# A delta-rule scan in two overlapping phases, with products for the inverse and for its transpose

### Which function is being tuned?

```
kk = kk / max(sqrt(sum(kk * kk)), 1e-12)
kb = bk * (1 + (a - 1) * b_k_a)
for d, w_lo in enumerate(split(bw_lo, 2)):               # two directions
    decay = exp(-0.606531 * sigmoid(b_w0[d] + tanh(w_lo) @ b_w_up[d]))
    def step(s, (r, w, k, v, kk, a)):
        s_kk = einsum('bhvk,bhk->bhv', s, kk)
        s = s * w - s_kk x (kk * a) + v x k              # x: outer product
        return s, einsum('bhvk,bhk->bhv', s, r)
```

### What does the change do?

In `stage_rwkv_in` the constant of the decay moves into the exps of the next stage, the backward scan runs over reversed tokens, the exclusive sums and the turning round go, and kk and a times kk get their signs there.

In `stage_rwkv` the loop runs over eleven slots s. In slot s phase one (grams and inversion) works on step n = s and phase two (state and y) on step b = s - 1; pri, gb, gk, vt, MT and dend have two copies. On TensorE the phases are interleaved by hand: grams with b of n, first state product of b, grams with k of n, U of b, then `wb` of level 1, the state and y products of b, `xb` of level 1, and the other levels. Levels take the masked blocks with predicated copies instead of masking et anew: `tri` is masked once. At levels 2 to 4 TensorE makes a second product `mtb` for the transpose, which VectorE takes by a predicated copy into MT; level 1 still transposes. ScalarE copies gb's and gk's third blocks, vt, Z and U. The factors of the next step are made after levels 3 and 4. The store no longer has a wait of its own within the scan. The diff, cut to its core (`...` for what is left out):

```diff
-                lv.done(V.tensor_tensor(kk[:, j, :], kk[:, j, :], tmp[:, 1, :], ALU.mult))
+                lv.done(V.scalar_tensor_tensor(kk[:, j, :], kk[:, j, :], -1.0, tmp[:, 1, :], ALU.mult, ALU.mult))
...
-                for d in range(2):
-                    lv.done(V.tensor_scalar(ld[:, d, j, :], ld[:, d, j, :], -DECAY, None, ALU.mult))
-                    lv.done(V.tensor_tensor_scan(cum[:, d, j, :], rst, ld[:, d, j, :], 0.0, ALU.mult, ALU.add))
...
-                lv.done(V.tensor_copy(tmp[:, 0, 0:10].unsqueeze(2), end))
-                lv.done(V.tensor_tensor(cum[:, 1, j, :], ld[:, 1, j, :], cum[:, 1, j, :], ALU.subtract))
-                lv.done(V.tensor_tensor(c64(cum), c64(cum), tmp[:, 0, 0:10].unsqueeze(2).to_broadcast([P, 10, R64]), ALU.add))
-                for d in range(2):
-                    lv.done(V.tensor_tensor(ld[:, d, j, :], cum[:, d, j, :], ld[:, d, j, :], ALU.subtract))
+                lv.done(V.scalar_tensor_tensor(av[:, j, :], av[:, j, :], -1.0, kk[:, j, :], ALU.mult, ALU.mult))
+                V.tensor_tensor_scan(cum[:, 0, j, :], rst, ld[:, 0, j, :], 0.0, ALU.mult, ALU.add)
+                lv.done(V.tensor_tensor_scan(cum[:, 1, j, ::-1], rst, ld[:, 1, j, ::-1], 0.0, ALU.mult, ALU.add))
...
         def act(act):
...
+            for s in range(NS + 1):
+                if s < NS:
+                    for d in range(2):
+                        act.wait_ge(gd_s[d], 2 * s + 1)
...
+                        A.activation(pairs_of(gb[s % 2][:, d, :, R64:]), block(d, 2), ACT.Copy)
+                        A.activation(pairs_of(vt[s % 2][:, d]), vblock(d), ACT.Copy).then_inc(ga_s[d], 1)
+                if s:
+                    for d in range(2):
+                        act.wait_ge(sq_s[d], 3 * s - 2)
+                        A.activation(Z[:, d], wb[d], ACT.Copy).then_inc(zc_s[d], 1)
+                if s < NS:
+                    for d in range(2):
+                        act.wait_ge(gd_s[d], 2 * s + 2)
+                        A.activation(pairs_of(gk[s % 2][:, d, :, 2 * R64:]), block(d, 2), ACT.Copy).then_inc(ga_s[d], 1)
+                if s:
+                    for d in range(2):
+                        act.wait_ge(sq_s[d], 3 * s - 1)
+                        A.activation(U[:, d], xb[d], ACT.Copy).then_inc(zc_s[d], 1)
...
         def pe(pe):
...
+                for l in range(1, 6 if n < NS else 2):
+                    for d in range(2) if n < NS else ():
+                        pe.wait_ge(lc_s[d], 10 * n + max(2 * l - 2, 1))
+                        products(wb[d], tri[:, d], M[:, d]).then_inc(lw_s[d], 1)
...
+                    if l == 1 and b >= 0:
+                        for d in range(2):
+                            pe.wait_ge(zc_s[d], 2 * b + 2)
+                            ... (80 records a direction: new state sb_, then yb_)
+                            mm.then_inc(sq_s[d], 1)
+                    for d in range(2) if n < NS else ():
+                        pe.wait_ge(wc_s[d], 5 * n + l)
+                        pe.wait_ge(lc_s[d], 10 * n + 2 * l - 1)
+                        if l < 5:
+                            products(xb[d], MT[p][:, d], W[:, d]).then_inc(lw_s[d], 1)
+                        else:
+                            products(xtb[d], W[:, d], MT[p][:, d]).then_inc(lw_s[d], 1)
+                    for d in range(2) if n < NS and 1 < l < 5 else ():
+                        if l == 2 and b >= 0:
+                            pe.wait_ge(ys_s[d], b + 1)
+                        products(mtb[d], W[:, d], MT[p][:, d]).then_inc(tw_s[d], 1)
...
         def dve(dve):
...
+                for l in range(1, 6):
+                    for d in range(2):
+                        dve.wait_ge(lw_s[d], 10 * n + 2 * l)
+                        if l < 5:
+                            V.copy_predicated(M[:, d], heads(lvl[:, 1 - d, l, :]).bitcast(INT), xb[d]).then_inc(lc_s[d], 1)
+                        if l == 1:
+                            dve.wait_ge(lc_s[d], 10 * n + 2 * l)
+                            V.transpose(flat(MT[p][:, d]), flat(M[:, d])).then_inc(lc_s[d], 1)
+                        elif l == 5:
+                            V.copy_predicated(MT[p][:, d], heads(lvl[:, d, l, :]).bitcast(INT), xtb[d]).then_inc(lc_s[d], 1)
+                    for d in range(2) if 1 < l < 5 else ():
+                        dve.wait_ge(tw_s[d], 3 * n + l - 1)
+                        V.copy_predicated(MT[p][:, d], heads(lvl[:, d, l, :]).bitcast(INT), mtb[d]).then_inc(lc_s[d], 1)
+                    if l == 1 and b >= 0:
+                        for d in range(2):
+                            state(b, d)
+                    if l in (3, 4) and n + 1 < NS:
+                        factors(n + 1, l - 3)
```

More of the change, by code:

```diff
@@ L1136, in stage_head_norm, with stage_rwkv_in @@
         return pe, act, dve, fetches
-    def stage_rwkv_in(pb, kk, av, ld, cum):
+    def stage_rwkv_in(pb, kk, av, cum):
+        ld = take(2, 4, T)
         wup, aup = take(512), take(512)
@@ L1230, in dve, with stage_rwkv @@
+                V.tensor_tensor_scan(cum[:, 0, j, :], rst, ld[:, 0, j, :], 0.0, ALU.mult, ALU.add)
+                lv.done(V.tensor_tensor_scan(cum[:, 1, j, ::-1], rst, ld[:, 1, j, ::-1], 0.0, ALU.mult, ALU.add))
             add(dve, 1)
         return pe, act, dve, fetches
-    def stage_rwkv(pb, kk, av, ex, cum, y, out_s):
-        pri = take(2, 4, 3 * R64)
+    def stage_rwkv(pb, kk, av, cum, y, out_s):
+        e12 = take(2, 4, R64 + 1)
+        e3 = rstd[:, 0:512].rearrange("p (d j t) -> p d j t", d=2, j=4)
+        pri = [take(2, 4, 3 * R64) for _ in range(2)]
@@ L1257, in stage_rwkv @@
[L1257 to L1261, removed]
+        tri = take(2, 4, R64)
+        gb = [take(2, 4, 2 * R64) for _ in range(2)]
+        gk = [take(2, 4, 3 * R64) for _ in range(2)]
+        vt = [take(2, 4, R64) for _ in range(2)]
+        M, W = take(2, 4, R64), take(2, 4, R64)
@@ new lines, in stage_rwkv @@
+        MT = [take(2, 4, R64) for _ in range(2)]
+        S = take(2, 4, R64)
+        dend = [take(2, 4) for _ in range(2)]
+        d4 = lambda v: v.rearrange("p (d j t) -> p d j t", d=2, j=4)
+        Z, U = d4(pb[:, 12, 0:512]), d4(pb[:, 14, 0:512])
+        sin = gk[1][:, :, :, 0:R64]
+        sav = rwkv_saved
+        two = lambda name: [sem(f"rw_{name}_{d}") for d in "fb"]
+        tw_s = two("level_turned")
+        ex_s, x_s, g_s, gd_s, ga_s, lc_s, lw_s, wc_s, mi_s, sq_s, zc_s, ss_s, ys_s = (two(k) for k in (
+            "exp", "factors", "grams", "grams_masked", "grams_copied", "level_taken", "level", "w_copied", "unit_set",
+            "state_products", "state_copies", "state", "y_taken"))
@@ L1265, in stage_rwkv @@
         steps = [(8, 9)] + [(9, 8)] + [(k, 7 - k) for k in range(8)]
+        NS = len(steps)
+        states = lambda n: n + (1 if n >= 2 else 0)
         def gcol(d, j):
@@ L1270, in vcol, with products @@
             return bank[:, 4 * d + j // 2, 384 + (j % 2) * 64:384 + (j % 2) * 64 + 64]
-        wb = [bank[:, 4 * d + 2, 0:256].rearrange("p (j t) -> p j t", j=4) for d in range(2)]
-        xb = [bank[:, 4 * d + 3, :].rearrange("p (m j t) -> p m j t", m=2, j=4) for d in range(2)]
-        def products(out, lhs, rhs):
+        quarter = lambda v: v.rearrange("p (j t) -> p j t", j=4)
+        wb = [quarter(bank[:, 4 * d + 2, 0:256]) for d in range(2)]
+        xb = [quarter(bank[:, 4 * d + 3, 0:256]) for d in range(2)]
+        xtb = [quarter(bank[:, 4 * d + 3, 256:512]) for d in range(2)]
+        mtb = [quarter(bank[:, 4 * d, 0:256]) for d in range(2)]
+        sb_, yb_ = ([quarter(bank[:, 4 * d + e, 256:512]) for d in range(2)] for e in range(2))
+        block = lambda d, m: bank[:, 4 * d:4 * d + 2, 0:384].rearrange("p b (j m t) -> p b j m t", j=2, m=3)[:, :, :, m, :]
+        vblock = lambda d: bank[:, 4 * d:4 * d + 2, 384:512].rearrange("p b (j t) -> p b j t", j=2)
+        pairs_of = lambda v: v.rearrange("p (b j) t -> p b j t", b=2)
+        heads = lambda m: m.unsqueeze(1).to_broadcast([P, 4, R64])
+        heads22 = lambda m: m.unsqueeze(1).unsqueeze(1).to_broadcast([P, 2, 2, R64])
+        def products(out, lhs, rhs, start=True, stop=True):
             for j in js:
                 for h in hp:
-                    mm = E.matmul(out[h, j, :], lhs[h, j, :], rhs[h, j, :], start=True, stop=True)
+                    mm = E.matmul(out[h, j, :], lhs[h, j, :], rhs[h, j, :], start=start, stop=stop)
             return mm
@@ L1286, in exps @@
             def exps(n, d):
[L1287 to L1290, removed]
+                c = steps[n][d]
+                t, e = slice(c * R64, c * R64 + R64), c * R64 + (R64 - 1 if d == 0 else 0)
+                if n:
+                    act.wait_ge(x_s[d], n)
@@ L1294, in act @@
                 for l in range(1, 6):
                     for d in range(2):
[L1296 to L1300, removed]
+                        act.wait_ge(lw_s[d], 10 * s + 2 * l - 1)
```

(24 more changed lines are left out.)

240 lines of the change are left out of this document (117 added, 123 removed).

### What does the profiler show before the change?

How to read it: one execution, slowest core, us unless ns; L and a number is a source line. 1 busy time by engine, 2 the same in 40 slices (tenths; PEclk the granted TensorE clock), 3 DMA queues, 4 the chain that set the end, 5 groups by cost and what they waited for, 6 DMA issues and landing times.

```text
span 3046.1 us, 52451 instructions
## 1 busy us (share of the span) xinstructions
PE 2492.1 (82%) x21552; PEld 2261.7 (74%) x21552; DVE 1399.3 (46%) x2542; ACT 870.9 (29%) x1577; POOL 0.2 (0%) x4
## 2 busy tenths in 40 slices
PE   4799398628888576999799499999984969999797
PEld 2799276226767266999799298888873959999796
DVE  2311734387787543222312458787885232222323
ACT  1322222211111013222311346565653132222211
POOL 0000000000000000000000000000000000000000
PEclk8899667559999798999899799999997989999898
DMA  5122424300000221222121233333340212222121
GB/s 193 51 74 76 138 88 146 97 18 6 3 3 3 73 83 35 76 76 76 53 70 57 82 87 95 94 94 90 97 130 4 69 42 63 75 76 76 51 69 53
DMA packets 319415, 216.50 MB, mean 71 GB/s; under 512 B 11640, under 2 KB 304902, under 8 KB 318854
## 3 DMA queue, kind: packets, MB, share of 16 engines
q1 hardware_dynamic: 260944, 179.66, 19.8%
q10 hardware_dynamic: 58294, 34.41, 3.8%
HBM read 205.74 MB, written 8.29 MB: 70 GB/s over the span
## 4 chain that ended last, share of the span: by engine, by line
PE 71%; DVE 21%; issue 3%; ACT 2%; DMA 1%; DVEq 1%; ACTq 1%; SPq 0%
PE bank L271 44%; PE bank L1991 10%; PE bank L1277 2%; PE bank L494 2%; DVE wide_low L289 1%; DVE arena L1419 1%; PE bank L2026 1%; DVE arena L1442 1%; PE bank L412 1%; ACT arena L487 1%; PE bank L2030 1%; DMA ring<-in_mod_w_dram 1%; DVE ring_low L2080 1%; DVE rstd L505 1%; PE bank L1179 1%
## 5 line engine op out<-in xcount | busy, mean ns | idle before, releaser
L271 PE MATMUL bank<-narrow_high,w_split 128*128 128x320 f32 x4096 | 774.0, 311 | 81.2 <-DVE w_split L279 81.2
L271 PEld LDWEIGHTS bank<-narrow_high,w_split 128*128 128x128 f32 x4096 | 648.2, 189 | 82.3 <-issue 82.3
L279 DVE TENSOR_TENSOR w_split<-ring,w_split 128x1024 fp32r<-128x1024 f32 (+1 forms) x192 | 229.4, 1202 | 596.7 <-ACT w_split L276 587.8
L271 PE MATMUL bank<-narrow_low,w_split 128*128 128x320 f32 x2048 | 469.6, 311 | 0.0
L271 PE MATMUL bank<-wide_high,w_split 128*128 128x320 f32 x1920 | 372.4, 316 | 85.5 <-DVE w_split L279 85.5
L276 ACT ACTIVATE w_split<-ring 128x1024 fp32r<-128x1024 f32 (+1 forms) x192 | 198.9, 1042 | 754.4 <-PE bank L271 409.4
L271 PEld LDWEIGHTS bank<-wide_high,w_split 128*128 128x128 f32 x1920 | 311.3, 194 | 87.5 <-issue 87.5
L271 PEld LDWEIGHTS bank<-narrow_low,w_split 128*128 128x128 f32 x2048 | 345.4, 189 | 0.0
L271 PE MATMUL bank<-wide_low,w_split 128*128 128x320 f32 x960 | 224.5, 316 | 0.0
L1991 PE MATMUL bank<-x_high,pair_high 128*128 128x320 f32 x768 | 187.2, 325 | 28.8 <-DVE ring_low L2080 28.7
L1648 DVE TENSOR_TENSOR arena<-arena,bank 128x640 f32 (+1 forms) x44 | 36.1, 821 | 369.0 <-PE bank L271 369.0
(11 more groups left out here) (353 smaller groups left out, 3102.9 us busy)
## 6 DMA issues: line engine op xcount, KB each, us to landing
ring<-in_mod_w_dram SPq DMA_DIRECT2D x96, 512.0 KB, 4.9
ring<-in_ffn_w_in_dram SPq DMA_DIRECT2D x88, 512.0 KB, 3.8
ring<-in_od_w_in_dram SPq DMA_DIRECT2D x48, 512.0 KB, 4.4
arena<-cumulative_decays ACTq DMA_DIRECT2D x80, 256.0 KB, 3.5
ring<-in_ev_w_in_dram SPq DMA_DIRECT2D x32, 512.0 KB, 3.8
ring<-in_ffn_w_out_dram SPq DMA_DIRECT2D x32, 512.0 KB, 3.9
ring<-in_od_w_out_dram SPq DMA_DIRECT2D x16, 512.0 KB, 4.1
ring<-in_ffn_w_out_dram SPq DMA_DIRECT2D x16, 384.0 KB, 3.3
```

Of the source, the lines that this page charges most:

```text
L271: mm = E.matmul(twin[pr][:, b, :], w_split[:, ws, w, k, :], r(k)[:, b * HT:(b + 1) * HT], start=st and n == 0, stop=en and n == 2)
L279: return V.tensor_tensor(w_split[:, ws, 1, 0:kt], ring[:, s, 0:kt], w_split[:, ws, 0, 0:kt].bitcast(F32), ALU.subtract)
```

### How long did it take before?

| | |
|---|---|
| median of 3 runs | 3042.19 us (3039.72 to 3044.2) |
| profiled execution | 3047.85 us, its span 3046.1 us |
| TensorE busy | 2492.1 us (82%) |
| VectorE busy | 1399.3 us (46%) |
| ScalarE busy | 870.9 us (29%) |
| mean granted TensorE clock | 0.899 |

### What happened to the run time?

New time over old: 0.9752, so faster.

The changed kernel takes 2965.11 us (median of 4 runs, 2959.42 to 2972.32) against 3040.95 before (4 runs, 3037.78 to 3044.2: the three of the table and one more): ratio 0.9752, 95% interval 0.9721 to 0.9782. The forecast was 2969.6, its range 2945 to 3000. The profiled execution took 2970.79 us.

A forecast was written before the change was run, and what follows sets the result against it. It took VectorE alone to bound stage_rwkv_in's tail and an order of waits between engines the scan. Gains of 18.3 + 1.7 + 52.6 = 72.6 us brought the median from 3042.19 to 2969.6 us, range 2945 to 3000.

The forecast's parts named there:

- Part 1: Tail of stage_rwkv_in, VectorE alone: removed operations save 4.70 us per j, less 0.5 for scalar-tensor operations; gain 18.3 us.
- Part 2: Opening of the scan: memset and identity copies move ahead of the wait for the turned state; gain 1.7 us.
- Part 3: The scan in stage_rwkv: eleven slots, steady ones of 27.6 us, sum 279.2 against 331.84; gain 52.6 us.
- A: TensorE's first work in a slot, v and gram products of both directions: 3.52 us.
- B: TensorE's first state product of step n-1, both directions, behind A: 1.86 us, ending at 5.38 in the slot.
- C: TensorE's key gram, behind B: 1.17 us per direction, no wait for its second direction, ending at 7.72.
- F: TensorE's state and y products of step n-1, behind the first wb: 2.32 us per direction, from 9.60 to 14.24.
- The slower rival: Predicated copies in the scan run at the reciprocal's pace, 1.66 us each: 136 us over the forecast, 3106; chance 0.05.
- No overlap: The scan's two phases don't overlap: slots of 29.5 us, 2987; chance 0.17 for 2980 to 3000, shared with met waits that cost.
- No gaps: TensorE runs the scan without stalls: 25.5 us a slot, 2950 in all; chance 0.12 for 2945 to 2960.
- Scan unchanged: VectorE's queue delays the next A through the factors, scan stays at 331.84 us: 3022 in all; chance 0.04.
- the aside on the rule: Levels 2 to 4: keeping VectorE's transposes gives 2.49 us a level, not 3.04, some 15 us lower in all, 2955.

The follow-up runs named there:

- e8: Changed kernel, products for the transpose kept, with only VectorE's two state updates moved, one to level 1 and one to level 2: 2968.26 us, ratio 0.9761.
- e4: Changed kernel with phase two of a step finished before the next slot's grams, same operations and engines: 2988.07 us, ratio 0.983.
- e7: e2 with y's products taken out of F and issued one j at a time behind levels 1 to 4, S held twice: 2921.21 us, ratio 0.9606.
- e1: Changed kernel with VectorE's transpose kept at levels 2 to 4, without the second product mtb and its copies: 2959.8 us, ratio 0.9727.
- e2: e1 with VectorE reordered: both copies before both transposes in each level, state updates at levels 1 and 2, one each: 2939.53 us, ratio 0.9655.

### Why was the prediction right?

**Part 1.** 18.3 predicted; 4 x (10.25 - 5.41) = 19.4 measured. The scalar-tensor operation took 0.83 and cost nothing (0.5 was taken), and the reversed scan starts 1.41 behind the forward one: reversing costs nothing, as the earlier trace rows suggested.

**Part 2.** 1.7 predicted. From the turned state's copy to the first product it was 4.23 (662.92 to 667.15) and is 2.41 (641.97 to 644.38): 1.8.

**Part 3.** 279.2 predicted, 282.1 measured. In the steady slot A ends at 3.54 (3.52 predicted) and B at 5.40 (5.38). The mis-sized term is C: 1.17 per direction was the length of the row of weight loads in the earlier trace rows, which ends with the last load; TensorE's next group starts 2.60 behind C's first record (813.54 to 816.14), not 2.34. From there on every position is 0.25 to 0.30 late and no more: F at 9.87 (9.60), `xb` of level 1 at 14.54 (14.24), `mtb` goes behind VectorE's y at 19.22 (18.97), a level 3.03 to 3.08 (3.04), the next A at 27.90 (27.62). Ten times 0.26 are 2.6 us, near the 2.9 by which the scan was missed; slots 0 and 1 were missed by 0.5 each and slot 2 (29.12 against 29.2) by nothing. The stalls came out as said: TensorE's work by the measured groups is A 3.54, B 1.86, C 2.60, D 0.94, F 4.67 and 26 products groups of the levels at 0.467 (four a level and six `mtb`), 25.7, which leaves 2.2 (2.1 predicted). One reason was misread: `mtb` is held by the program's wait for y, and not because its own bank is still being read (see e8).

**The predicated copy** was the price without a row. It takes 437 and 443 ns on the mean. Two in a row start 0.33 apart where both products are there (the row of two at 827.23 takes 0.76): the lower bound, as taken. The slower rival, at 1.66, falls.

**The sum.** 19.4 + 1.8 + 49.7 = 70.9 against 72.6 predicted. The profiled executions differ by 77.1; the other 6 lie outside: the loop of part 1 starts 1.5 earlier, and what follows the scan takes 2042.5 and not 2047.1 us, in code that the diff leaves alone. That is scatter: over the nine traces of this case what follows the scan takes 2034.8 to 2047.1 us.

**The rivals.** No overlap: e4 shows what it looks like (waits ahead of C, 30.23 a slot, near the 29.5 worked out), and after has none of it. No gaps: 27.90 and not 25.5; the gaps were in the hand-over of the levels, where the prediction put them, and e7 closes all but 0.4 us of them. Scan unchanged: falls, by 49.7 us.

**Where it was wrong** is the aside on the rule. The Trainium skill (VectorE: DVE Perf Modes, "Rules for kernel authors") prefers VectorE's transpose inside 32x32 blocks. The sign held, but not the 15 us, for two reasons. Level 1's 2.49 was applied to levels 3 and 4 too, where VectorE makes the factors; that load was left out, and they took 2.97 and 2.94. And three levels of 3.04 were counted, where the prediction's own positions have two (20.60, 23.64, 26.68); the third, behind the state updates, had nothing to lose (2.50 and 2.48). e1 measured 5.5. More of it showed only with VectorE's order changed: between e8 and e2, which both have the states apart, are 30.4 us of scan, but 7 of them are what e8 loses by its wait for y, and a part comes from e2's paired order.

### What carries over to other kernels?

A loop of waits between three engines can be followed as one engine's queue, with each group's first wanted time against the time at which its data comes; that gave every position of the slot within 0.3 us, and the error was a row's length taken for its pace. When work is moved between engines, the order of what stays must be chosen anew: the transposes alone were worth 5.5 us of scan, with VectorE's order changed too 23.4, and the state updates' move alone cost 7, through a wait that stood behind them. Where gaps remain in the bounding engine's queue, products that nobody needs soon (here y) can be cut into pieces and put there.

### What was not expected of the hardware?

The order of four short VectorE operations shows in their pace: copy, transpose, copy, transpose, each transpose reading the copy before it, took 1.66 us in e1 (826.86 to 828.52); copy, copy, transpose, transpose took 1.43 in e2 (816.20 to 817.63). The second direction does not wait for the first's result, and so fills some of the 0.46 us between a result and its reader. The second of two independent scans of 640 columns started 1.41 us behind the first, whose row is 1.49 long.
